# Expert loop: v rows gathered half a unit behind the u rows, free places counted upward through a unit

## The edit

The order of the gathers within a unit changes. Before, row k of u was followed by row k of v of the same unit. After, the first half of a unit's turn pairs v rows 8 to 15 of the unit before with u rows 0 to 7, and the second half pairs v rows 0 to 7 with u rows 8 to 15. Ahead of the loop only the first eight v rows of unit 1 are issued instead of all sixteen; the last unit's turn issues what is left. Inside the loop GpSimd waits for the semaphores `v_free` and `u_free` to reach 1, 2, ... 16 and takes sixteen off each at the end of the turn, where it waited for one and took one off per row. The number of rows, their places and the work of the other engines are the same.

```diff
@@ -740,22 +740,37 @@
                 chosen_by = [expert[:, 0, :], expert[:, 1, :], first_expert]
                 FIRST = 2
 
+                def u_gather(p, k):
+                    g.indirect_dma_start(u_place(l, k), None, A["peer_u"],
+                                         bass.IndirectOffsetOnAxis(chosen_by[p][:, k:k + 1], 0)).then_inc(u_in[k], 16)
+
+                def v_gather(p, k):
+                    g.indirect_dma_start(v_place(l, k), None, A["peer_v"],
+                                         bass.IndirectOffsetOnAxis(chosen_by[p][:, k:k + 1], 0)).then_inc(v_in[k], 16)
+
                 def u_row(p, k):
                     pool.wait_ge(u_free, 1)
                     pool.sem_inc(u_free, -1)
-                    g.indirect_dma_start(u_place(l, k), None, A["peer_u"],
-                                         bass.IndirectOffsetOnAxis(chosen_by[p][:, k:k + 1], 0)).then_inc(u_in[k], 16)
+                    u_gather(p, k)
 
                 def v_row(p, k):
                     pool.wait_ge(v_free, 1)
                     pool.sem_inc(v_free, -1)
-                    g.indirect_dma_start(v_place(l, k), None, A["peer_v"],
-                                         bass.IndirectOffsetOnAxis(chosen_by[p][:, k:k + 1], 0)).then_inc(v_in[k], 16)
+                    v_gather(p, k)
 
                 def unit_rows(p):
-                    for k in range(TOPK):
-                        u_row(p, k)
-                        v_row(p, k)
+                    for j in range(GRP):
+                        pool.wait_ge(v_free, j + 1)
+                        v_gather(1 - p, GRP + j)
+                        pool.wait_ge(u_free, j + 1)
+                        u_gather(p, j)
+                    for j in range(GRP):
+                        pool.wait_ge(v_free, GRP + j + 1)
+                        v_gather(p, j)
+                        pool.wait_ge(u_free, GRP + j + 1)
+                        u_gather(p, GRP + j)
+                    pool.sem_inc(v_free, -TOPK)
+                    pool.sem_inc(u_free, -TOPK)
 
                 def weights_used():
                     pool.wait_ge(experts_open, 1)
@@ -801,7 +816,7 @@
                     v_row(FIRST, k)
                     u_row(1, k + 2)
                 u_row(1, 15)
-                for k in range(TOPK):
+                for k in range(GRP):
                     v_row(1, k)
                 with pool.Fori(0, UNITS // 2 - 2) as n2:
                     for p in range(2):
@@ -814,12 +829,12 @@
                 pool.wait_ge(expert_ready, 1)
                 pool.sem_inc(expert_ready, -1)
                 for j in range(GRP):
+                    v_row(0, GRP + j)
                     u_row(1, j)
-                    v_row(1, j)
                 for j in range(GRP):
                     u_row(1, GRP + j)
-                for j in range(GRP):
-                    v_row(1, GRP + j)
+                for k in range(TOPK):
+                    v_row(1, k)
                 if l + 1 < DEPTH:
                     pool.wait_ge(u_free, U_SLOTS)
                     g.memset(qTz[:], 0.0).then_inc(zeroed_for_act, 1)
```

## The computation

```python
def peer_ffn(h, w_q, sub_keys, expert_u, expert_v):
    ...
    top, pos = lax.top_k(cand, PEER_TOPK)                     # 16 of 256 pairs of keys
    eidx = jnp.take_along_axis(cidx, pos, axis=-1)            # rows of two tables of 16384 x 1024, f32
    gate = jax.nn.softmax(top, axis=-1).astype(h.dtype)
    def chunk(args):                                          # 128 tokens
        hc, ec, gc = args
        u = expert_u[ec]
        act = jax.nn.gelu(jnp.einsum('td,thkd->thk', hc, u), approximate=False)
        return jnp.einsum('thk,thkd->td', gc * act, expert_v[ec])
```

## The kernel as it stood

| | before |
|---|---|
| median of three runs | 2848.86 us |
| profiled execution, its own time | 2850.35 us |
| span of that execution | 2848.6 us |
| PE busy | 2478.3 us (87%) |
| VectorE (DVE) busy | 1966.8 us (69%) |
| GpSimd (POOL) busy | 1066.7 us (37%) |
| DMA queue of the row gathers | 537.84 MB, 47.6% of 16 engines' span |
| other DMA queue with much traffic | 273.62 MB, 30.1% |

### Its profile

How to read it: one execution, slowest core, us unless ns; L and a number is a source line. 1 busy time by engine, 2 the same in 40 slices (tenths; PEclk the granted TensorE clock), 3 DMA queues, 4 the chain that set the end, 5 groups by cost and what they waited for, 6 DMA issues and landing times. The chain is left out here.

```text
span 2848.6 us, 34273 instructions
## 1 busy us (share of the span) xinstructions
PE 2478.3 (87%) x11358; PEld 1729.2 (61%) x11358; DVE 1966.8 (69%) x3799; ACT 767.6 (27%) x1069; POOL 1066.7 (37%) x1124
## 2 busy tenths in 40 slices
PE   6889887778779899787778789999799999999998
PEld 5665333333337574333333349989699889987898
DVE  7887788878888776788878865566655445554554
ACT  3321001000113320001000124447343343344443
POOL 2336777777770357777777730020000000000000
PEclk9999998988889999898888889999999899998999
DMA  9689999999999779999999985553556356641464
GB/s 343 236 291 399 405 410 410 409 409 410 410 389 332 250 287 407 410 410 410 409 409 410 410 301 175 179 162 94 155 167 187 119 156 188 188 170 45 146 186 133
DMA packets 424198, 812.79 MB, mean 285 GB/s; under 512 B 26025, under 2 KB 262131, under 8 KB 424095
## 3 DMA queue, kind: packets, MB, share of 16 engines
q0 software_dynamic: 147968, 537.84, 47.6%
q1 hardware_dynamic: 276126, 273.62, 30.1%
HBM read 810.32 MB, written 1.05 MB: 285 GB/s over the span
## 5 line engine op out<-in xcount | busy, mean ns | idle before, releaser
L1729 PE MATMUL ps<-weight_ring,arena 128*128 128x512 f32 x1640 | 836.7, 670 | 240.1 <-PEq L1726 123.2
L1729 PEld LDWEIGHTS ps<-weight_ring,arena 128*128 128x128 f32 x1640 | 348.6, 217 | 721.2 <-issue 721.2
L2396 DVE CUSTOM_DVE_ANT_0 arena<-arena,ps 128x1024 f32<-128x1024 f32 x384 | 455.6, 1217 | 157.2 <-DMA arena<-in_peer_u,expert 136.9
L1403 PE MATMUL ps<-hT_hi,ring_lo 128*128 128x256 f32 (+1 forms) x1856 | 528.6, 285 | 0.0
L1979 DVE TENSOR_TENSOR ring_lo<-weight_ring,w_hi 128x3072 fp32r<-128x3072 f32 (+1 forms) x104 | 332.1, 3194 | 263.4 <-DVEq L1978 263.3
L1401 PE MATMUL ps<-hT_hi,w_hi 128*128 128x256 f32 x1536 | 438.1, 285 | 9.8 <-PEq L1759 8.5
L1402 PE MATMUL ps<-hT_lo,w_hi 128*128 128x256 f32 x1536 | 437.3, 285 | 0.0
L752 POOL DMA_INDIRECT weight_ring<-in_peer_v,expert x390 | 372.0, 954 | 123.0 <-issue 64.0
L746 POOL DMA_INDIRECT arena<-in_peer_u,expert x360 | 340.9, 947 | 128.7 <-issue 60.6
L1403 PEld LDWEIGHTS ps<-hT_hi,ring_lo 128*128 128x128 f32 (+1 forms) x1856 | 357.0, 192 | 0.0
L1401 PEld LDWEIGHTS ps<-hT_hi,w_hi 128*128 128x128 f32 x1536 | 297.4, 194 | 16.5 <-issue 13.3
(11 more groups left out here) (366 smaller groups left out, 3696.9 us busy)
## 6 DMA issues: line engine op xcount, KB each, us to landing
weight_ring<-in_w_ada SPq DMA_DIRECT2D x48, 1024.0 KB, 6.8
weight_ring<-in_ffn_w_gate SPq DMA_DIRECT2D x88, 512.0 KB, 4.0
weight_ring<-in_ffn_w_up SPq DMA_DIRECT2D x88, 512.0 KB, 5.3
weight_ring<-in_ffn_w_down SPq DMA_DIRECT2D x88, 512.0 KB, 5.9
weight_ring<-in_peer_wq SPq DMA_DIRECT2D x16, 1024.0 KB, 8.5
weight_ring<-in_w_in SPq DMA_DIRECT2D x14, 1024.0 KB, 9.5
weight_ring<-in_rg_w_in SPq DMA_DIRECT2D x12, 896.0 KB, 4.8
weight_ring<-in_w_out SPq DMA_DIRECT2D x8, 1024.0 KB, 7.8
```

Of the source, the lines that this page charges most:

```text
L1403: ins = mm(where, w_low, s_high, start=False, stop=(k == len(pairs) - 1))
L1729: ins = mm(ps[:, 2 * t + c, :], diag[:, k, :], v_place(l, k)[:, c * N:(c + 1) * N], start=False, stop=False, skip_group_check=True)
L2396: ins = v.tensor_tensor_reduce(out=row, in0=row, in1=h_rows(t), scale=1.0, scalar=0.0, op0=ALU.mult, op1=ALU.add, accum_out=dots[:, g, j:j ...
```

## Forecast, written ahead of the run

Gathered-row transfers were taken as the expert loop's bound. 2848.9 us plus 2*2.5 (start) plus 1.2 (hole before unit 15) minus 1.2 (tails) gave about 2853.9, predicted as 2854 us, range 2847 to 2862.

## Timing with the edit

New time over old: 1.003, so close to no change.

| | before | after |
|---|---|---|
| median | 2848.86 us (14 runs, 2839.77 to 2852.91) | 2857.15 us (14 runs, 2850.12 to 2860.51) |
| ratio to before | | 1.003, 95% interval 1.0019 to 1.004 |
| profiled execution, its own time | 2850.35 us | 2853.2 us |
| PE busy | 2478.3 us | 2448.9 us |
| mean granted TensorE clock (share of full speed) | 0.923 | 0.970 |

The kernel is slower by 8.3 us, 0.3%. The stages can be compared place by place: the delay grows to 6.5 us by the first gather of layer 1 and to 11.8 us by the start of the second block. The second block, which the change doesn't touch, took 2848.6 - 1690.2 = 1158 us in the profile before and 2851.4 - 1702.0 = 1149 us in the profile after, so the two profiled executions alone, 2.9 us apart, understate the change.

What follows compares the result with a forecast made beforehand.

Steps and rivals of the forecast that it cites:

- Transfers bound the loop: Expert loop, 320 to 700 us: DMA saturated at 409 GB/s, so order or fewer decrements cannot shorten it.
- The start hole: Start of each layer, before unit 2's expert numbers: new hole of about 5 us, losing 3.5 to 4.9 us.
- the old waits: Last four v rows of unit 1 waiting for a free place, 0.78 us each; removing them wins 1.7 us.
- a later hole of 5.5 us: Layer 0, before unit 15: idle time of 5.5 us that cost 3.5 us of transfer, used to price the start.
- The hole before unit 15: Layer 0, wait for unit 15's numbers: stays and may grow by one row's 1.2 us.
- The tail: End of each layer, sixteen v rows last instead of eight: minus 0.6 us per layer.
- The way to the other side: PE works steadily behind v rows, hole costs only the old waits, tails win 3 us each: 2843 us; faster 0.10.

## Looking back

### Why the prediction had the direction and the main cause, and missed on three terms

The forecast was 2854 us, 5 us slower than before, in a range of 2847 to 2862 us, with nearly even chances for "within 0.2%" (0.46) and "slower" (0.44); measured were 2857.15 us, 8.3 us or 0.3% slower than the 2848.86 us before.

**The main cause** is a hole in the stream of gathers at the start of the loop over the units, in both layers. GpSimd now reaches its wait for the expert numbers of unit 2 with eight v rows of unit 1 still unissued, whose numbers it already has. It idles 5.98 us there. With all sixteen v rows put back ahead of that wait, and the new order and counting kept, the kernel took 2849.69 us (ratio 1.0005, 0.9995 to 1.0015). With only the hole added to the kernel before, it took 2855.36 us (1.0028, 1.0016 to 1.0039). The traces say the same. In layer 1 the stream of gathers, from the first issued to the last v row, took 660.8 to 661.5 us in the three kernels without the hole and 665.8 to 666.8 us in the three with it, in either order. In layer 0 it took 669.2 and 670.7 us in the old order and 672.4 us in the new order without the hole, against 672.8 us in the old order and 675.7 and 676.5 us in the new order with it: there the hole adds 2 to 4 us, and the new order some 2 to 3 us of its own.

- *Transfers bound the loop, so neither the order nor a decrement fewer per row can shorten its middle.* Held. DMA moved 409 GB/s before and 410 after between 320 and 700 us, and the new counting alone, in the old order, gave 2847.69 us (0.999 to 1.0007).
- *The start hole: about 5 us of idle time, 3.5 to 4.9 us of lost transfer, less 1.7 us that the old waits had cost, a net of 2 to 3 us per layer.* The mechanism was right, the size too small. The idle time was 5.98 us, since GpSimd goes on 0.8 us after the numbers are written. In the 20 us around it the transfers lost 5.6 us in layer 0 and 4.8 in layer 1, against 1.8 and 0.6 before: a net of 3.8 and 4.2 us. Two inputs of the term were off.

  First, 3.5 us was what a later hole of 5.5 us costs, in the saturated stage, where the rows ahead of it land 10.4 us after their issue; ahead of the start hole the v rows of the new kernel landed 6.6 us (layer 0) and 6.9 us (layer 1) after issue, so less lay queued to cover it. The other traces bear this out: with the hole alone in the old order the rows ahead of it landed 8.8 us after issue in layer 0 and 7.8 us in layer 1, and the holes of 6.08 us cost 3.8 and 5.3 us; the hole of 4.35 us that the new kernel has ahead of unit 15, with rows landing after 7.7 us, cost (410-371)*40/410 = 3.8 us. No run changed the length of the queue by itself.

  Second, the 1.7 us credited to the old waits did not repeat: the two kernels that kept these waits and had no hole (the counting alone, and the new order with all sixteen v rows first) lost only 0.3 and 0.6 us in layer 0 and under 0.1 and 0.4 us in layer 1. What slowed that one stretch of the kernel before stays open.
- *The hole before unit 15 grows by 1.2 us.* It did not grow. GpSimd's idle time there fell from 5.49 to 4.35 us, and the transfer between 800 and 840 us went from 374 to 371 GB/s, 0.3 us. A loss of just this size came up elsewhere, and that is luck: between 760 and 800 us the transfer fell from 410 to 398 GB/s, which is 1.2 us. The two experiments that kept the new order there show it too (398 and 395 GB/s), the two in the old order do not (410 both).

  At that place, between the first and the second gather behind the wait for the numbers of unit 14, GpSimd idles 1.56 us in all three kernels with the new order and 0.30 us in the three with the old one; in layer 1, where no kernel has this idle time, the new kernel still moved 410 GB/s from 1560 to 1620 us. What GpSimd does in that time the profile does not show, and no run took it away, so this cause is likely and not shown. The rows also landed sooner (8.2 us after issue between 760 and 800 us, 10.9 us before), so less was queued to cover it. The waits for the numbers inside the loop are no explanation: they grew from 1.0 to 1.5 us a unit to 0.9 to 2.3 us, but so they did with the new counting in the old order, which lost nothing there.
- *The tail wins 0.6 us per layer.* Wrong in sign. From the issue of the last v row to the end of TensorE's last product before it lay 13.4 us (layer 0) and 17.5 us (layer 1), after it 14.3 and 18.6 us: a loss of 0.9 and 1.1 us. The step that TensorE begins its last products when the first of the sixteen rows lands, and thereby within 1 us of where it began before relative to the last row, held: it began the last thirteen rows 11.3 us ahead of the last v row's issue before and 11.7 us ahead after in layer 0, 7.7 and 7.6 us in layer 1. What failed is that the products behind it were taken to last as long as before. They took 26.1 us in both layers where they had taken 24.7 and 25.2 us.

  TensorE now starts them after 10.38 us of idle time, and the granted clock of the 20 us from 840 us on was 0.66 (a mean of the levels 1.2 and 2.4 GHz) against 0.91 before, so the first 32 products took 16.99 us instead of 15.67. In layer 1 the clock's part is less sure: with the hole taken out, the same tail with 10.81 us of idle time took 17.4 us there, as before, and its first 32 products 16.14 us. With the first eight of those v rows issued earlier again, the clock of the stretch in layer 0 was 1.00 and the last product ended 0.9 us earlier than in the new kernel; the kernel took 2855.72 us, a gain that its interval does not resolve. The Trainium skill (TensorE: Matmul & The Clock Gate, Part 1: The HAM clock gate) says of this clock that "the default state is throttled, and activity releases the throttle". The granted clock of 0.66 after 10.38 us of idle time, and of 1.00 where the rows kept TensorE busy, agree.
- *The way to the other side: TensorE works steadily behind the v rows, and the tails gain.* The first half came true: between 320 and 700 us its granted clock rose from 0.87 to 1.00. It gained nothing, because TensorE was idle a quarter of that time either way (291 us busy of 380 before, 287 after) and the end of each layer hangs on the last rows.

With the sizes measured, layer 0 is 3.8 (start) + 0.3 + 1.2 (losses after it) + 0.9 (tail) = 6.2 us; its last product in fact ended 5.1 us later (874.95 against 869.82 us), in a profile whose gathers ran 0.9 us ahead of the other's when they came to the hole (eighth v row at 267.31 against 268.24 us). Layer 1 adds 4.2 + 1.1 = 5.3 us, and the unchanged stretch between the layers 1.3 us, which is within its scatter: it took between 136.8 and 139.5 us in six profiled executions. So the profiles stand 11.8 us apart at the start of the second block, but the medians only 8.3 us. The second block, the same code in every kernel here, took between 1149 and 1158 us in those six executions. Much of this is the scatter of single executions: the profiled one of the new kernel was 4.0 us below its kernel's median, that of the kernel before 1.5 us above. Whether the remaining 3.5 us are chance too or come of the later start stays open. The kernel with the earlier rows in its tail came to the second block nearly as late (1699.1 us) as the old order with the hole (1700.2 us), and took 1155 us for it where that one took 1149.

### What to carry to other kernels

When a stream of transfers is the bound, look where an in-order issuer stands at a wait for new addresses while it still holds rows whose addresses it has. Shifting one stream half a unit behind another cost nothing in the middle of this kernel and was paid at the seam where the pipeline fills, and less surely at the end of the loop. Price such a hole at nearly its full length unless the trace at that very place shows a queue long enough to cover it: here 1.5 to 2.0 us of a hole (its idle time beyond the usual 0.30 us, less the transfer lost) were covered where rows landed 8.8 to 10.4 us after issue, and at most 0.9 us where they landed after 6.6 to 7.8 us. The queue also fills again slowly: GpSimd issues a row each 1.24 us, and at 410 GB/s DMA moves its 0.52 MB in 1.28 us, so the issuer gains only 0.04 us a row on the transfers. Taking a semaphore decrement per row off the issuing engine was worth nothing here: the 0.30 us between two gathers stayed. And take the cost of a small wait from more than one trace: the same waits went with a loss of 1.8 us in one profile and of 0.3 and 0.6 us in two others.

### What the runs showed of the hardware

TensorE's granted clock went with how its idle time was cut, and not only with how much there was. In the old order it waited 3 to 7 us before each half unit; in the new one it waits 0.58 us after nearly each row, and at most some 2 us. The first fence is the kernel before, the second the kernel after, at about the same time (the last row of the first fence ends where the view was cut, at 610 us):

```profile
576.45 5.10 PE L1729 MATMUL ps<-weight_ring,arena 128*128 128x512 f32 x8 [5.28 <-PEq L1726]
...
597.43 13.00 PE L1729 MATMUL ps<-weight_ring,arena 128*128 128x512 f32 x23 [5.58 <-DVE arena L2417]
```
```profile
577.16 1.98 PE L1744 MATMUL ps<-hT,arena 128*128 128x512 f32 x4 [0.58 <-DMA hT<-in_peer_v,expert]
579.72 1.98 PE L1744 MATMUL ps<-arena 128*128 128x512 f32 x4 [0.58 <-DMA arena<-in_peer_v,expert]
```

Between 320 and 700 us the busy share was 77% and 75% and the granted clock 0.87 and 1.00; the mean product of the costliest L1729 group (L1744 after) took 670 and 619 ns over the whole kernel. The kernels of the experiments fall in line over the same stretch: 0.85 and 0.86 in the old order, 0.99 twice in the new one. Here that buys no time, as TensorE is not the bound.
